# A mixer block of attention and short convolution: another order of the convolution's slots among tiles and attention blocks

**Trace summary.** How to read it: one execution, slowest core, us unless ns; L and a number is a source line. 1 busy time by engine, 2 the same in 40 slices (tenths; PEclk the granted TensorE clock), 3 DMA queues, 4 the chain that set the end, 5 groups by cost and what they waited for, 6 DMA issues and landing times.

```text
span 1735.9 us, 35493 instructions; the slowest of 8 cores (1717.9 to 1735.9 us)
## 1 busy us (share of the span) xinstructions
PE 1584.6 (91%) x13904; PEld 983.2 (57%) x13904; DVE 581.4 (33%) x1176; ACT 808.9 (47%) x1164; POOL 118.5 (7%) x172
## 2 busy tenths in 40 slices
PE   1888999999999999999999999999998888899997
PEld 1444445466666666666666666666666666444443
DVE  2665365631332242133224213222422222133333
ACT  2554334245555545555554554555456676411111
POOL 2111011100000000000000000000000010000000
PEclk9877899999999999999999999999999899999998
DMA  8643233220301021030103103001210143433342
GB/s 210 189 143 131 89 112 109 49 39 7 56 19 20 20 49 32 7 56 19 20 19 56 26 8 56 19 20 20 44 62 8 38 92 68 98 146 146 146 164 103
DMA packets 41430, 117.83 MB, mean 68 GB/s; under 512 B 3378, under 2 KB 24114, under 8 KB 32818
## 3 DMA queue, kind: packets, MB, share of 16 engines
q1 hardware_dynamic: 31332, 79.86, 13.3%
q0 software_dynamic: 9936, 35.69, 11.8%
HBM read 134.45 MB, written 16.78 MB: 87 GB/s over the span
## 4 chain that ended last, share of the span: by engine, by line
PE 77%; DVE 8%; issue 6%; ACT 5%; POOL 2%; DMA 2%; DVEq 0%; ACTq 0%; SPq 0%; POOLq 0%
PE PS L384 22%; PE PS L566 13%; PE PS L359 13%; PE PS L418 12%; PE PS L405 11%; PE PS L331 4%; POOL SMALL L981 2%; DVE QN L764 2%; ACT JNK L601 2%; PE PS L311 2%; DMA WQA<-x_own 2%; ACT PG L686 1%; DVE MIX L744 1%; ACT MIX L584 1%; DVE OGQ L829 1%
## 5 line engine op out<-in xcount | busy, mean ns | idle before, releaser
L686 ACT ACTIVATE PG<-PS,SMALL 128x1024 bf16<-128x1024 f32 x512 | 568.9, 1116 | 501.0 <-PE PS L405 499.3
L384 PE MATMUL PS<-HN,WR 128*128 128x512 bf16 x2048 | 497.7, 385 | 2.1 <-issue 2.1
L384 PEld LDWEIGHTS PS<-HN,WR 128*128 128x128 bf16 x2048 | 199.4, 99 | 235.7 <-issue 29.3
L418 PE MATMUL PS<-V,PG 128*128 128x129 bf16 x4096 | 319.6, 221 | 14.5 <-ACT PG L686 9.2
L418 PEld LDWEIGHTS PS<-V,PG 128*128 128x128 bf16 x4096 | 266.3, 98 | 98.8 <-issue 34.6
L359 PE MATMUL PS<-WQA,HN 128*128 128x128 bf16 x4096 | 275.8, 221 | 43.3 <-DVE QN L764 41.2
L359 PEld LDWEIGHTS PS<-WQA,HN 128*128 128x128 bf16 x4096 | 251.8, 99 | 108.4 <-issue 65.2
L566 PE MATMUL PS<-HN,MIX 128*128 128x512 bf16 x1024 | 221.3, 379 | 0.0
L566 PEld LDWEIGHTS PS<-HN,MIX 128*128 128x128 bf16 x1024 | 100.1, 98 | 120.3
L405 PE MATMUL PS<-QT,KT 128*128 128x512 bf16 x512 | 155.1, 385 | 2.7 <-DVE QT L811 2.7
L405 PE MATMUL PS<-OGQ,KT 128*128 128x512 bf16 x512 | 153.2, 381 | 0.0
(11 more groups left out here) (93 smaller groups left out, 1011.9 us busy)
## 6 DMA issues: line engine op xcount, KB each, us to landing
WR<-wcv POOLq DMA_DIRECT2D x32, 512.0 KB, 6.2
MIX<-x_own SPq DMA_DIRECT2D x11, 1024.0 KB, 5.0
WQA<-x_own SPq DMA_DIRECT2D x10, 1024.0 KB, 4.9
MIX<-x_oth SPq DMA_DIRECT2D x10, 1024.0 KB, 4.9
TAB<-tabk SPq DMA_DIRECT2D x32, 256.0 KB, 3.7
HN<-wout POOLq DMA_DIRECT2D x16, 512.0 KB, 10.5
WQA<-x_oth SPq DMA_DIRECT2D x6, 1024.0 KB, 4.9
WR<-x_own SPq DMA_DIRECT2D x6, 1024.0 KB, 5.0
```

The costliest lines, as they stand in the source:

```text
L384: ins = pe.matmul(out=PS[:, conv_bank(n), :], lhsT=WC[wi % 2][:, kc, :], rhs=HN[:, b, kc, :], start=(kc == 0), stop=(kc == KC - 1))
L418: ins = pe.matmul(out=PS[:, 4 + qt // 2, (qt % 2) * 256:(qt % 2) * 256 + 129], lhsT=PT[e % 3][:, i, qt * 128:(qt + 1) * 128], rhs=V1[:, kt ...
L686: act.activation(out=PT[e % 3], in_=PS[:, 2 * (e % 2):2 * (e % 2) + 2, :], func=AF.Exp, bias=NEGB, scale=1.0).then_inc(a_ex, 1)
```

**Timings so far.**

- median of 3 runs: 1736.95 us (1735.04 to 1737.27)
- profiled execution: 1737.43 us
- its span (slowest core): 1735.9 us; cores 1717.9 to 1735.9 us
- TensorE matmul busy: 1584.6 us, 91%
- ScalarE busy: 808.9 us, 47%
- VectorE busy: 581.4 us, 33%
- GpSimd busy: 118.5 us, 7%
- mean granted TensorE clock, cores 0 to 3 / 4 to 7: 0.967 / 0.978
- chain that ended last: PE 77%, DVE 8%, issue 6%, ACT 5%

**Reference program.**

```python
hn = rmsnorm(h, norm_in)                                    # (4, 4096, 2048)
q, k, v, g_attn, cb, cc, cx, g_conv = split(hn @ w_in)      # 1024, 256, 256, 1024, 4 x 1024 columns
attn = gqa_attention(q, k, v, q_norm, k_norm, tables) * silu(g_attn)
       # 8 query heads, 2 kv heads of 128; q and k normalised per head, axial rotary; no mask
conv = short_conv(cb, cc, cx, conv_w, conv_b) * silu(g_conv)
       # cb * (conv_b + sum_j conv_w[j] * (cc * cx)[t - 1 + j]), three taps per channel
h = h + concat([attn, conv]) @ w_out
out = rmsnorm(h, norm_final)
```

**Modification.** The halo tile is now tile 0, and the own tiles follow. The slots get an order of their own: the first 16 go through the token blocks of the first four weights as the own tiles become ready. Stage 1 still has 32 slots, but 11 of them stand behind own tiles 4, 5 and 8 to 16, and the others, one or two each, behind the other half's tiles and the end. The remaining 96 go to blocks 0 to 30: four each in blocks 0 to 3, three each in 4 to 29, two in 30. One function `fill` does what a segment of eight parts does in any block; the number of segments per block is 6, 5 or 4, and banks 6 and 7 alternate by segment. K's normalisation and rotary run one iteration later. The convolution's result is built in TC and the shifted U instead of a buffer Y of its own, whose place now holds two further weight buffers in stage 1; the output weights have other places and are loaded in blocks 17, 29, 30 and 31.

```diff
-HALO = NOT
+HALO = 0
-CBLK = 24
+N1 = 32
+CONV = [(CC, 0), (CX, 0), (CC, 1), (CX, 1), (CB, 0), (GC, 0), (CC, 2), (CX, 2), (CB, 1), (GC, 1),
+        (CC, 3), (CX, 3), (CB, 2), (GC, 2), (CB, 3), (GC, 3)]
+CONV += [(4 * j + kind, b) for j in range(1, 7) for kind in (CC, CX, CB, GC) for b in range(4)]
+CONV += [(28 + kind, b) for kind in (CC, CX) for b in range(4)]
+CONV += [(30, 0), (30, 1), (31, 0), (30, 2), (31, 1), (30, 3), (31, 2), (31, 3)]
+S1_COUNT = {4: 1, 5: 1, 17: 2, 18: 2, 19: 2}
+S1_COUNT.update({f: 1 for f in list(range(8, 17)) + list(range(20, NFR))})
+NSLOT = [4] * 4 + [3] * 26 + [2, 0]
+SLOT0 = [N1 + sum(NSLOT[:k]) for k in range(NBLK + 1)]
+NSEG = [NSLOT[k] + (2 if k + 1 < NBLK else 0) for k in range(NBLK)]
+SEG0 = [sum(NSEG[:k]) for k in range(NBLK + 1)]
+def seg_bank(k, seg):
+    return 6 + (SEG0[k] + seg) % 2
...
+            def fill(k, seg, half):
+                n0 = SLOT0[k]
+                bank, other = seg_bank(k, seg), seg_bank(k, seg + 1)
+                if seg == 0:
+                    if half == 0:
+                        wait_conv_read(pe, n0 - 2)
...
+                    if half == 4 and k > 0:
+                        wait_conv_read(pe, n0 - 1)
+                        o_transposes(k - 1, other)
+                    q_project(k + 1, bank, half)
+                elif seg == 1:
...
+                    conv_project(n0, range(2 * half, 2 * half + 2))
+                elif seg == 2:
+                    if half == 0:
+                        pe.wait_ge(v_qn, NPAIR + k + 2)
+                    gate_project(k + 1, bank, half)
+                elif seg == 3:
...
+                    if half == 4:
+                        pe.wait_ge(v_gate, k + 2)
+                        q_transposes(k + 1, other)
+                    conv_project(n0 + 1, range(2 * half, 2 * half + 2))
...
+                for n in s1_slots(f):
+                    if n >= 2:
+                        wait_conv_read(pe, n - 2)
+                    conv_project(n, range(KC))
...
-                    if k < CBLK:
-                        n0 = 32 + 4 * k
-                        for hq in range(3 * s, 3 * s + 3):
...
-                    else:
-                        if s < 4 and k + 1 < NBLK:
...
-                            q_project(k + 1, 6, 2 * s)
-                            q_project(k + 1, 6, 2 * s + 1)
...
-                        if 6 <= s < 14 and k + 1 < NBLK:
-                            if s == 6:
-                                pe.wait_ge(v_qn, NPAIR + k + 2)
-                            gate_project(k + 1, 6, s - 6)
...
+                    for hq in range(NSEG[k] * 8 * s // NST, NSEG[k] * 8 * (s + 1) // NST):
+                        fill(k, *divmod(hq, 8))
...
+            def after_seg(k, seg):
+                return -(-(seg + 1) * NST // max(NSEG[k], 1))
...
-                        if s == 4:
-                            q_squares(k + 1, 6)
...
+                    if s == after_seg(k, 0) and k + 1 < NBLK:
+                        q_squares(k + 1, seg_bank(k, 0))
...
+                if f >= 3 and f % 2 == 1:
+                    qk_ms((f - 3) // 2)
+                if f >= 4 and f % 2 == 0:
+                    k_post((f - 4) // 2)
```

More of the change, by code:

```diff
@@ L33, with last_front, s1_slots, w_home @@
 CC, CX, CB, GC = 0, 1, 2, 3
[L35 to L41, removed]
+def last_front(p):
+    return 2 * p + 2
+N1 = 32
[4 more added lines that the diff above has]
+CONV += [(30, 0), (30, 1), (31, 0), (30, 2), (31, 1), (30, 3), (31, 2), (31, 3)]
+CONV_AT = {slot: n for n, slot in enumerate(CONV)}
+NCONV = len(CONV)
+S1_COUNT = {4: 1, 5: 1, 17: 2, 18: 2, 19: 2}
+S1_COUNT.update({f: 1 for f in list(range(8, 17)) + list(range(20, NFR))})
+S1_FIRST = {f: sum(S1_COUNT.get(i, 0) for i in range(f)) for f in range(-1, NFR)}
+S1_HALO = {5: 0, 23: 1}
+def s1_slots(f):
+    return range(S1_FIRST[f], S1_FIRST[f] + S1_COUNT.get(f, 0))
+def w_home(wi):
+    return wi % 4 if wi < 8 else wi % 2
+def w_load_no(wi):
+    return wi // 4 + 1 if wi < 8 else 3 + (wi - 8) // 2
+def w_prev(wi):
+    return wi - 4 if wi < 10 else wi - 2
+NSLOT = [4] * 4 + [3] * 26 + [2, 0]
[4 more added lines that the diff above has]
+    return 6 + (SEG0[k] + seg) % 2
+def slot_block(n):
+    return [k for k in range(NBLK) if SLOT0[k] <= n < SLOT0[k + 1]][0]
 def conv_bank(n):
-    if n < 32:
+    if n < N1:
         return 6 + n % 2
-    return 6 if n % 4 == 2 else 7
+    k = slot_block(n)
+    i = n - SLOT0[k]
+    return seg_bank(k, 1 if i == 0 else i + 2)
+HALO_IN = {}
+for _n in range(N1, NCONV):
+    _k, _wi = slot_block(_n), CONV[_n][0]
+    if _n - SLOT0[_k] == 2 and _wi % 4 in (CC, CX) and _wi not in HALO_IN.values():
+        HALO_IN[_k] = _wi
+def count_before(n, kind):
+    return len([1 for wi, b in CONV[:n] if wi % 4 == kind])
 def build_program():
@@ L125, in build_program @@
     WGA = WQA[:, 1, :].rearrange("p (k c) -> p k c", k=KC)
-    WC = [WR[:, i, :].rearrange("p (k c) -> p k c", k=KC) for i in range(2)]
-    WOUT = [HN[:, r, :, :].rearrange("p a b -> p (a b)").rearrange("p (e d) -> p e d", e=4) for r in range(NQB)]
+    WCF = [WR[:, 0, :], WR[:, 1, :], MIX[:, 6, :], MIX[:, 7, :]]
+    WC = [w.rearrange("p (k c) -> p k c", k=KC) for w in WCF]
+    V0 = V1[:, 0, :, :].rearrange("p a b -> p (a b)")
+    WOUT = [KT[:, 0, 0:D], KT[:, 0, D:2 * D], V0[:, 0:D], V0[:, D:2 * D]]
+    for r in range(3):
+        hn_blk = HN[:, r, :, :].rearrange("p a b -> p (a b)")
+        WOUT += [hn_blk[:, i * D:(i + 1) * D] for i in range(4)]
     GFIN = U[:, 0:2048]
@@ L166, in build_program @@
         d_tabq = sem("d_tabq")
-        d_wc = [sem("d_wc0"), sem("d_wc1")]
+        d_wc = [sem("d_wc%d" % i) for i in range(4)]
         d_wq = sem("d_wq")
@@ L277, in _ @@
                 load_x(f)
-                if f >= 8 and f % 2 == 0 and f // 2 - 2 < NPAIR:
-                    load_tabk(f // 2 - 2)
+                if f >= 10 and f % 2 == 0:
+                    load_tabk((f - 6) // 2)
+            load_tabk(NPAIR - 2)
             load_tabk(NPAIR - 1)
@@ L387, in conv_project, with conv_halo @@
                     ins.then_inc(s_conv[kind], 1)
[L389 to L394, removed]
+            def conv_halo(wi, bank, col):
+                for kc in range(KC):
+                    ins = pe.matmul(out=PS[:, bank, col:col + 2], lhsT=WC[w_home(wi)][:, kc, :],
+                                    rhs=HH[:, kc, :], start=(kc == 0), stop=(kc == KC - 1))
+                ins.then_inc(s_hcc if wi % 4 == CC else s_hcx, 1)
             def scores(e):
@@ L426, in _ @@
                 if f + 1 < NFR:
[L427 to L433, removed]
+                    if f - 1 in S1_HALO:
+                        pe.wait_ge(v_halo, S1_HALO[f - 1] + 1)
@@ L434, in _ @@
+                    if f >= 6 and f % 2 == 0:
+                        pe.wait_ge(a_kt, (f - 6) // 2 + 1)
                     front_transposes(f + 1)
-                if f != HALO:
+                if f > 0:
                     kv_project(f)
[L437 to L442, removed]
-                    else:
-                        pe.wait_ge(v_ht, min(f + 2, NFR))
-                        k_transposes(p, 5)
@@ L446, in _ @@
[L446 to L469, removed]
@@ L470, in _ @@
-            pe.wait_ge(a_kt, NPAIR)
-            q_transposes(0, 5)
+                if f >= 5 and f % 2 == 1:
+                    pe.wait_ge(v_ht, min(f + 2, NFR))
+                    k_transposes((f - 5) // 2, 5)
+                for n in s1_slots(f):
+                    if n >= 2:
+                        wait_conv_read(pe, n - 2)
+                    conv_project(n, range(KC))
+                if f in S1_HALO:
+                    pe.wait_ge(a_ht, f + 2)
+                    conv_halo(4 * S1_HALO[f] + CC, 4, 0)
+                    conv_halo(4 * S1_HALO[f] + CX, 4, 2)
@@ new lines, in _ @@
+            for half in range(8):
+                q_project(0, 4, half)
+            pe.wait_ge(a_kt, NPAIR - 2)
+            k_transposes(NPAIR - 2, 5)
+            wait_conv_read(pe, N1 - 4)
+            conv_project(N1 - 2, range(KC))
+            pe.wait_ge(v_qn, NPAIR - 1)
+            pe.wait_ge(a_v, NPAIR - 1)
+            for half in range(8):
+                gate_project(0, 1, half)
+            pe.wait_ge(a_kt, NPAIR - 1)
+            k_transposes(NPAIR - 1, 5)
+            wait_conv_read(pe, N1 - 3)
@@ L550, in _ @@
+                    for hq in range(NSEG[k] * 8 * s // NST, NSEG[k] * 8 * (s + 1) // NST):
+                        fill(k, *divmod(hq, 8))
+                    if k == NBLK - 1 and s == 2:
+                        wait_conv_read(pe, NCONV - 2)
+                        o_transposes(k - 1, seg_bank(k, 0))
                     values(e)
@@ L654, in _ @@
             for f in range(NFR):
+                for n in s1_slots(f - 1):
+                    conv_evict(n)
+                if f - 1 in S1_HALO:
+                    halo_evict(S1_HALO[f - 1], 4)
                 if f + 1 < NFR:
                     front_copy(f + 1)
```

(122 more changed lines are left out.)

308 lines of the change are left out of this document (138 added, 170 removed).

**Predicted.** The prediction took TensorE to set the pace nearly everywhere. From 1737 us it took 71 us for blocks 0 to 30 and a net 28 us for the stage of the tiles, giving 1638 us, between 1618 and 1662.

**After the run.** Change in run time: -6.9%.

The changed kernel takes 1615.52 us (median of 4 runs, 1614.95 to 1617.43) against 1737.11 us for the kernel before on the same chip: the ratio is 0.9306, with a 95% interval of 0.9287 to 0.9324. The profiled execution's span is 1615.9 us, and all eight cores lie between 1610.5 and 1615.9 us. The forecast was 1638 us, in a range of 1618 to 1662 us, so the direction was right and the range was missed by 2.5 us at its fast end.

The account below looks back on a forecast made before the run.

Parts of the forecast that it names:

- Attention blocks: forecast 71 us less: Blocks 0 to 30: 1045 us against 1116, as 4 x 37.3 + 26 x 33.1 + 30 + 5 for halos.
- blocks of three slots: Attention blocks with three convolution slots: 32.7 us each, 33.1 with the waits left.
- a block of four slots: Full attention block: 38.1 us less 0.9 of Q wait and about 1.0 of smaller waits and halos, 36.2 us; summed with 37.3.
- Block 30: Last of blocks 0 to 30: entered in the sum with 30 us.
- The wait for the normalised Q: TensorE's waits for Q in blocks 0 to 23, 21.6 us, should nearly vanish as Q's squares finish a step earlier.
- remaining 0.4 us of waits a block: Attention blocks with three slots: 0.4 us of waits left, taking 32.7 us to 33.1 us.
- Stage 1: forecast 28 us less: Stage of the tiles: 41 us gained ahead of the other tiles, 13 us given back among own tiles, net 28 us.
- 41 us less in the other half's tiles: 11 of 32 slots move ahead of the other half's tiles: 11 x 3.7 = 41 us.
- 13 us more among the own tiles: Own tiles: a slot fits into idle time and restores the clock, but nine tiles wait longer on VectorE; 13 us given back.
- an own tile as 8.7 us: Own tiles, 8.7 us each, need 3.45 us of projection and about 0.9 of transposes; 3.45 more fits into idle time.
- a mean clock of 0.94: Other half's tiles: the stretch's clock of 0.94, at which each moved slot was priced at 3.7 us.
- The strongest way to the other side: Low clock spreads: blocks 0 to 30 at 0.93, own tiles 38 us longer, about 1741 us; chance of slower 0.03.

**Why the prediction was wrong.**

The main cause of the outcome is that matmuls of the convolution moved from where TensorE was already full into stretches where it waited and ran at a reduced clock: this was worth some 51 to 60 of the 120 us. Beside it, steps of ScalarE and VectorE that TensorE waited for moved too, worth some 36 to 45 us. (A slot is one block of 16 such matmuls.) Half of the 120 us lies in the attention blocks. With the 96 slots put back into blocks 0 to 23 and ScalarE's work on the projections at its old steps, stage 1 (the stage of the tiles) staying as changed, the kernel took 1677 to 1679 us instead of 1615.5, and its blocks 0 to 30 took 1103.0 us instead of 1042.9. Of these 60 us an estimated 36 belong to the place of the slots and 24 to ScalarE's earlier steps. The rest lies in stage 1, which ended 51.4 us earlier: 15 to 24 us of it are the place of 11 slots, 12 to 21 us the order of VectorE's steps and K's transposes, and some 8 us a clock of 0.81 that only one die of the kernel before was granted.

**Attention blocks: forecast 71 us less, measured 69.0 us less on the slowest cores.** The forecast took blocks of three slots to be bound by TensorE at full clock, 33.1 us each and 5 us of halos in all; blocks 4 to 29 took 33.35 us each, halos included. For a block of four slots it worked out 36.2 us and then summed with 37.3, without a reason; blocks 0 to 3 took 36.3 us, and 37.3 us with ScalarE's squares of Q put back by a step. Block 30 took 30.6 us for 30. The wait for the normalised Q was forecast to nearly vanish; it fell from 41.2 us in all to nothing that the profile lists. The forecast's remaining 0.4 us of waits a block is met in size by another wait, for the output of the block before, 13.3 us in 31 blocks. In the kernel before, the seven blocks without convolution took 194 us on one core and 201 us on the slowest, and blocks 0 to 30 took 1102.5 us on one core and 1111.9 on the slowest, so up to 9 of the 69 us belong to its worse cores.

**Stage 1: forecast 28 us less, measured 51.4 us less. This is the step that failed.** Two parts were forecast: 41 us less in the other half's tiles, for the slots taken out, and 13 us more among the own tiles. Measured were 54.3 us less and 2.9 us more. The 13 us were too little for what the slots cost among the own tiles (16.5 to 26.6 us), and the edits to the order of VectorE's steps, which the sum had at nothing, and the clock brought 28 to 36 us. The runs split it so; the own stage, 16 tiles of 128 tokens, ends behind the K and V projection of the other half's first tile:

| | own stage ends | first scores |
|---|---|---|
| changed kernel | 164.6 us | 316.2 us |
| its K normalisation an iteration earlier | 163.4 us | 315.0 us |
| its 11 slots of the own tiles late | 138.0 us | 331.3 us |
| both of these | 146.9 us | 338.5 us |
| and the mean of squares early | 158.3 us | 349.9 us |
| and K's transposes early | 159.7 us | 352.1 us |
| kernel before, slowest core | 161.7 us | 367.6 us |

*The slots.* The 41 us were right in size: with the 11 slots put back, the other half's tiles took 193.3 us instead of 151.6, 41.7 us more. Among the own tiles the slots cost 26.6 us (138.0 to 164.6), or 16.5 us with K's normalisation early, where the forecast gave back 13. It had read an own tile as 8.7 us, but that stretch of the trace also holds the halo tile and the first tiles and slots of the other half; a pair of own tiles took 14.3 to 15.0 us, so 7.3 us a tile. Less the 4.4 us of its own matmuls that is 3.0 us of room, less than the 3.45 us of a slot. The net gain from the slots' place was 15.1 to 23.5 us instead of 28.

*What was put at nothing.* The other 28 to 36 us of stage 1 came from edits to which the forecast gave no term, or from the clock. A pair of own tiles was set by VectorE's loop: normalisation of two tiles, K's normalisation and rotary, with a wait of 1.57 us for ScalarE, one of 1.66 us for GpSimd and one of 1.6 to 2.3 us for TensorE's transposes inside. The change also takes waits out of this loop. In the kernel before, moving just the mean-of-squares step, with its power on GpSimd, behind K's normalisation brought 23 us (1728.8 to 1705.9) and made a pair 13.1 to 13.7 us long. In the changed kernel with the slots and K's normalisation put back, the same step was worth 11.4 us of stage 1 (338.5 to 349.9). K's later normalisation was worth 7.2 us without the slots among the own tiles (338.5 to 331.3) and nothing with them (315.0 early, 316.2 late). These gains don't add. The timelines suggest why, as each shortens the same gap in a pair of tiles, which the changed kernel no longer has.

*The clock.* From 161.7 to 230 us TensorE was busy all the time and was granted 0.81, which by itself costs 68.3 x 0.19 = 13 us; after the change it was granted 1.00 there. That fits the 12.6 us that remain of the 54.3 once the 41.7 us of the slots are taken off. The forecast spread a mean clock of 0.94 over the moved slots only, where it belonged to all work of that stretch. But on the other die of the kernel before, cores were granted 0.97 to 1.00 in that stretch and began attention at 357 to 363 us, against 365 to 368, so some 8 us of the gain belong to the die that was worse off.

Between the last two rows of the table lie the halo tile's place and the early loads of x and weights. The own stage differs by 2 us only. With the halo tile first the third own tile started later (49.2 us against 43.3); with it in the middle the transposes of the two tiles behind it stood 5.0 us apart, 3.42 us of it a wait. These two about cancel. No run has the halo tile's place or the loads alone, and none has the early slots without the other edits, so what the slots alone would bring to the kernel before stays open.

That the forecast came within 23 us of the measured time is partly luck: in stage 1 a net gain of the slots that was put too high (28 us, measured 15.1 to 23.5) stood in for part of the edits that were put at nothing.

**The strongest way to the other side did not happen.** It was that the low clock would spread with denser work and give 1741 us. The clock went the other way, to 1.00 in every stretch from the own tiles to block 31 and 0.98 in the output projection. The Trainium skill's page "TensorE: Matmul & The Clock Gate", in its Part 1 on the clock gate, says that the default state is throttled and activity releases the throttle, and the direction of this agrees with the traces here: 0.76 to 0.77 among own tiles with gaps, 1.00 with the gaps filled. It is not the whole of it, as the 0.81 lasted through 68 us without a gap.

**What to carry to other kernels.**

Filler belongs where the bounding engine has gaps, and its price there is not its own duration: with all else as in the changed kernel, two slots, 6.9 us of matmuls, made a pair of own tiles 4.8 us longer (11.0 to 15.8), and 3.4 us longer (12.4 to 15.8) where K's normalisation came early and the gaps were wider, while the same matmuls cost all their time in a stretch that TensorE fills. Price the filler by a kernel that differs in nothing else: against the kernel before, whose pairs took 14.7 us, it looked like 1.2 us, because other edits had shortened the pair meanwhile. Before pricing such a move, follow the loop of the engine that ends the gap, instruction by instruction: a 0.15 us instruction that waits 1.6 us ahead of other work was worth 23 us here. And when several parts of a change shorten the same gap, expect their gains to overlap, so undo them one at a time and together.

**What the runs showed of the hardware.**

A gap of 2.7 us was followed by matmuls near the lower of the clock's two levels for some 3 to 6 us (a group of eight value matmuls took 1.07 us instead of 0.62). But gaps of about this size did not always do it. The kernel with slots, K's normalisation and mean of squares put back had 3.15 and 1.78 us of gaps in every 14.2 us, and was granted 1.00 from 100 to 120 us, 0.98 up to 140 us and 0.85 up to 160 us. With K's transposes put back too, it had gaps of 2.7 and 0.5 to 1.6 us in every 15 us and was granted 0.80 to 0.85 all along. With only slots and K's normalisation put back it had 1.4 and 1.8 us in every 12.4 us and was granted 0.98 on average. What decides between them these runs do not settle.

Apart from these two levels, the slowest core of the kernel before was granted 0.81 from 162 to about 230 us, through gapless matmuls, while cores of the other die had 0.97 to 1.00. It had set in earlier, among tiles with gaps: from 84 us on a tile's K and V projection without a gap ahead of it took 4.37 us on this core, against 3.62 us at full clock. It did not end on all cores of the die together: from 200 to 220 us cores 0 and 1 were granted 0.93, cores 2 and 3 still 0.81. The same page of the Trainium skill, in the same part, names a peak-current limit that takes a whole die to 13/16, which is 0.8125; the value agrees with the 0.81, the cause no run here shows. Its advice to budget that clock for sustained all-core dense matmuls does not fit these runs: all eight cores of the changed kernel were granted 0.989 to 0.994 on average over 1,616 us at 94% busy. The measurement decides.
